# Input norm's bias through TensorE: bias row by mask row into PSUM, scaled rows by the identity added onto it

## The chip, the cores and the metric

The kernel runs on all 8 cores of one Trainium2 chip. No core talks to another: each computes the 64 output rows of its own chunk, from the rows up to them. The metric is the device time of the slowest core, in microseconds (us). All tensors are float32.

## What is computed

One layer of a hybrid encoder block: 16 learned rows are put ahead of 512 input rows of width 1024, and the whole is layer-normalised. Then come one input projection, sparse indexed attention beside an RWKV time mix, an output projection, a gated convolution FFN, and two more norms. The change touches only the first norm:

```python
def layer_norm(x, g, b, eps=LN_EPS):
    mu = jnp.mean(x, -1, keepdims=True)
    var = jnp.mean(jnp.square(x - mu), -1, keepdims=True)
    return (x - mu) * lax.rsqrt(var + eps) * g + b

h = jnp.concatenate([meta_b, x], axis=1)     # 16 + 512 rows of 1024
h = layer_norm(h, ln_in_g, ln_in_b)
p = h @ w_in[l]
```

## The kernel before

Every core works on T = 528 rows. A core with an earlier chunk has fewer real rows; the rest stand in front as zeros. Since a row of zeros would come out of the norm as the bias, the bias is multiplied by a mask that is 1 for real rows and 0 for the others (real_col, one value per row).

The rows come as 5 tiles of 78, 128, 128, 128 and 66 rows (ROWS), with rows on partitions. The projections need the norm's result turned round, 1024 columns on partitions in 8 blocks (KT_D) of 128, and split into a high and a low part (hT_hi, hT_lo), so that three products of the parts stand for one of float32.

Each engine has an order written out by hand and runs it in that order; semaphores join them.

- SP issues the loads: the tiles (xin), real_col, the mask distances, the first weights, then the parameter rows (par_rows).
- VectorE (DVE), per tile: statistics (L1183 to L1186), then centering and gain in one instruction (center_rows, L1190). Later low_in (L1195): what TensorE wrote, less its high part.
- GpSimd (POOL), per tile: rstd, variance to the power -1/2 (L741), and for tiles 0 to 3 the add of scaled rows and masked bias (L752, into h_tok). Then the low parts of weights 0 and 2 (low_part, L500).
- ScalarE (ACT), for tiles 0 to 3: the bias row times the mask column into h_tok (L919). For every tile: the centered rows times rstd (scaled, L910) and the evacuation of the turned tile to hT_hi (high_in, L915). Between them it makes high parts of weights (high_parts, L897).
- Tile 4, the core's own rows (h_own, which a residual needs later), gets its bias on VectorE (L1219).
- TensorE (PE), per tile: 8 transposes (L1645) into one of 4 PSUM slots. Then come two transposes of the parameter rows (L1650, L1651) and the projections (projection, through the helper mm at L1612): 48 matmuls of 264 columns for each block of 128 columns. The first needs the high and low parts of its weight and of tiles 0 to 2, its second half those of tiles 3 and 4.

run_in (L1608) issues float32 matmuls of mask by ident whose result nobody reads.

## Time and profile before

| | |
|---|---|
| median of 3 runs | 394.79 us (393.08 to 399.25) |
| the profiled execution | 391.03 us, span 389.3 us |
| spans of the 8 cores | 379.1 to 389.3 us; core 7 is the slowest and is the one shown |
| busy, share of the span | PE 326.1 us (84%), DVE 208.8 (54%), ACT 126.1 (32%), POOL 81.9 (21%) |
| chain that ended last | PE 42%, issue 24%, DVE 21%, DMA 4%, POOL 3%, ACT 3% |

PE is TensorE's matmuls and PEld its weight loads, which overlap them. A busy PE is not a PE at its peak, since matmuls are pipelined. The chain is followed back from the last instruction, at each step to what released it; "issue" is time in which the engine waited for nothing that the profile shows. The clock in a view of windows is the granted TensorE clock as a share of 2.4 GHz: 1.00 is 2.4 GHz, 0.50 is 1.2 GHz.

### The profile page before, as it was taken

What the parts mean: (1) busy time and instruction counts of PE and PEld (TensorE: products, weight loads), DVE (VectorE), ACT (ScalarE), POOL (GpSimd) and SP (SyncE); (2) the same over time, 40 slices, a digit from 0 to 9 for tenths busy, and PEclk for the clock granted to TensorE, in tenths of its full rate; (3) what the DMA queues carried; (4) which work ended last, traced back from release to release, by engine and by line L of the source; (5) the groups of instructions that cost most, each with busy time, mean ns of one, the idle gap of its engine ahead of it and who ended that gap; (6) DMA issues with size and microseconds to landing.
All of it is one profiled execution on the core that took longest, in us unless ns stands there. A gap on an engine that the chain in (4) does not pass through costs nothing.

```text
span 389.3 us, 7671 instructions; the slowest of 8 cores (379.1 to 389.3 us)
## 1 busy us (share of the span) xinstructions
PE 326.1 (84%) x3186; PEld 229.4 (59%) x3186; DVE 208.8 (54%) x368; ACT 126.1 (32%) x233; POOL 81.9 (21%) x150
## 2 busy tenths in 40 slices
PE   0148999997889998999259799997988899999991
PEld 0138999883279884867257588886835333344330
DVE  2899521389982289398989865452133204040303
ACT  1565255693052435443111446342300001211100
POOL 5779522005301088860000000000000100000001
PEclk9999999998989998699755599999589899999997
DMA  7952833001951400790597000699607979999001
GB/s 193 261 136 59 221 93 95 2 0 46 240 122 29 112 26 15 227 314 4 125 264 195 0 3 3 195 301 341 249 2 223 330 233 316 303 341 355 6 0 27
DMA packets 41238, 58.47 MB, mean 150 GB/s; under 512 B 13518, under 2 KB 27619, under 8 KB 41205
## 3 DMA queue, kind: packets, MB, share of 16 engines
q1 hardware_dynamic: 40565, 56.29, 48.3%
q10 hardware_dynamic: 640, 1.71, 1.8%
q8 instruction: 25, 0.41, 0.5%
q14 instruction: 8, 0.07, 0.1%
HBM read 56.13 MB, written 1.33 MB: 148 GB/s over the span
## 4 chain that ended last, share of the span: by engine, by line
PE 42%; issue 24%; DVE 21%; DMA 4%; POOL 3%; ACT 3%; POOLq 0%; DVEq 0%; SPq 0%
PE slot L1612 32%; PE slot L1733 3%; DVE SC L1307 3%; DMA xin<-x_rows 3%; DVE m L1304 3%; PE slot L1695 2%; DVE Xi L1400 2%; DVE ptmp L1398 2%; POOL h_tok L752 2%; PE slot L1820 2%; DMA w_raw<-w_in 2%; PE slot L1608 2%; DVE csig L1315 1%; POOL mv L741 1%; DVE TOK L1428 1%
## 5 line engine op out<-in xcount | busy, mean ns | idle before, releaser
L1612 PE MATMUL slot<-hT_hi,w_hi 128*128 128x264 f32 x176 | 52.5, 298 | 0.0
L1612 PE MATMUL slot<-hT_lo,w_hi 128*128 128x264 f32 x176 | 51.5, 293 | 0.0
L1612 PE MATMUL slot<-hT_hi,w_lo 128*128 128x264 f32 x176 | 51.5, 292 | 0.0
L872 POOL TENSOR_TENSOR row_rstd<-row_var,mhalf 128x2 f32<-128x2 f32 (+1 forms) x2 | 2.1, 1066 | 208.8 <-DVE row_var L1540 208.8
L1612 PEld LDWEIGHTS slot<-hT_hi,w_hi 128*128 128x128 f32 x176 | 34.7, 197 | 0.8 <-ACT csig L935 0.4
L1612 PEld LDWEIGHTS slot<-hT_lo,w_hi 128*128 128x128 f32 x176 | 34.8, 198 | 0.0
L1612 PEld LDWEIGHTS slot<-hT_hi,w_lo 128*128 128x128 f32 x176 | 34.7, 197 | 0.0
L1612 PE MATMUL slot<-TOK,N 32*32 32x64 f32 x352 | 20.4, 266 | 10.8 <-DMA N<-blocks_out 6.4
L1645 PE MATMUL slot<-ident,h_tok 128*128 128x128 f32 (+1 forms) x32 | 7.2, 406 | 25.2 <-POOL h_tok L752 25.2
L1612 PEld LDWEIGHTS slot<-TOK,N 32*32 32x32 f32 x352 | 17.2, 139 | 12.3 <-DMA N<-blocks_out 6.6
L500 DVE TENSOR_TENSOR w_lo<-w_raw,w_hi 128x1024 fp32r<-128x1024 f32 x9 | 13.3, 1480 | 17.7 <-ACT w_hi L897 17.6
L1645 PEld LDWEIGHTS slot<-ident,h_tok 128*128 128x128 f32 (+1 forms) x32 | 5.8, 224 | 26.2 <-issue 17.3
L1572 DVE TENSOR_TENSOR tap_terms<-gbuf,parT 128x512 f32<-128x512 f32 (+1 forms) x6 | 3.6, 644 | 32.8 <-ACT gbuf L1153 32.8
L1092 ACT ACTIVATE TOK<-slot 32x512 f32<-32x512 f32 x15 | 8.8, 589 | 34.1 <-PE slot L1612 34.0
L1608 PE MATMUL slot<-mask,ident 128*128 128x128 f32 x104 | 15.4, 299 | 3.0 <-DVE Z L1481 2.4
L1733 PE MATMUL slot<-w_raw,h_win 128*68 128x512 f32 (+1 forms) x32 | 14.3, 596 | 3.5 <-DVE Aa L1323 2.0
L967 ACT ACTIVATE praw<-slot,parT 128x528 f32<-128x528 f32 x9 | 6.3, 702 | 33.4 <-PE slot L1612 33.4
L897 ACT ACTIVATE w_hi<-w_raw 128x1024 fp32r<-128x1024 f32 x11 | 11.6, 1052 | 15.9 <-DMA w_raw<-w_in 15.9
L1608 PEld LDWEIGHTS slot<-mask,ident 128*128 128x128 f32 x104 | 13.8, 207 | 4.0 <-DVE Z L1481 2.5
L815 POOL TENSOR_TENSOR Aa<-Aa,Pp 128x576 f32<-128x576 f32 x4 | 7.3, 1813 | 27.6 <-ACT Pp L1051 19.4
L1526 DVE SCALAR_TENSOR_TENSOR hx<-hx,slot 128x768 f32<-128x768 f32 (+1 forms) x2 | 1.6, 822 | 20.4 <-PE slot L1695 14.6
L1304 DVE MAX8 m<-SC 66x8 f32<-66x528 f32 x17 | 12.0, 706 | 0.5
(361 smaller groups left out, 742.3 us busy)
## 6 DMA issues: line engine op xcount, KB each, us to landing
w_raw<-w_in SPq DMA_DIRECT2D x11, 512.0 KB, 6.3
raw_keys<-w_ffn_up SPq DMA_DIRECT2D x9, 512.0 KB, 9.1
raw_keys<-w_ffn_down SPq DMA_DIRECT2D x7, 512.0 KB, 10.9
raw_parts<-w_ffn_up SPq DMA_DIRECT2D x6, 384.0 KB, 11.8
w_raw<-w_in SPq DMA_DIRECT2D x8, 256.0 KB, 2.9
w_raw<-w_out SPq DMA_DIRECT2D x4, 512.0 KB, 7.1
raw_parts<-w_out SPq DMA_DIRECT2D x4, 512.0 KB, 11.7
raw_pair<-w_ffn_up SPq DMA_DIRECT2D x4, 512.0 KB, 15.9
```

The source lines that it names most:

```text
L500: eng.tensor_tensor(lo, raw_weights(u), hi, ALU.subtract).then_inc(s("low_pool" if u in POOL_UNITS else "low"), 1)
L752: pool.tensor_tensor(v, v, xin[0:ROWS[i], i, :], ALU.add).then_inc(s("normed"), 1)
L897: A(weight_parts(u)[0], raw_weights(u), ACT.Copy).then_inc(s("high"), 1)
L1092: last = A(of_all(rows, p, 1), by_head(job, rows), ACT.Copy)
L1304: then(V.max(best[:, 0, :], sc))
L1307: then(V.match_replace(sc, best[:, int(taken < 8), :], sc, TAKEN))
L1398: then(V.tensor_tensor(new, N3[:, j + 1:BLK, j:j + 1].to_broadcast([r, w, c]), X3[:, j:j + 1, 0:c].to_broadcast([r, w, c]), ALU.mult))
L1400: last = V.tensor_tensor(X3[:, j + 1:BLK, 0:c], X3[:, j + 1:BLK, 0:c], new, ALU.add)
L1608: pe.matmul(slot(job)[:, 0:P], ident[:, :], mask[:, :], start=True, stop=True)
L1612: last = pe.matmul(dst, a, b, start=n == 0, stop=n == len(pairs) - 1)
L1645: last = pe.transpose(slot(job)[:, P * k:P * k + r], token_rows(i)[:, P * k:P * (k + 1)], ident[0:r, 0:r])
L1733: last = pe.matmul(slot(job)[0:WB, cols], h_win[:, k, :], w[:, cols], start=k == 0, stop=k == KT_D - 1)
```

## The change

The bias no longer enters by an add of rows. For each tile TensorE first multiplies a piece of the bias row (1 by 128, the stationary operand) by the mask as a row (real_cols, 1 by the tile's rows, a new input). That opens the accumulation in the tile's PSUM slot. Then it multiplies the scaled rows by the identity, with accumulation, which turns them and adds them onto the bias. What were transposes are ordinary float32 matmuls now. The bias matmuls of tiles 0 to 3 stand ahead of all others on TensorE, those of tile 4 behind tile 3.

The adds on GpSimd, the bias rows on ScalarE and h_tok go. ScalarE's order is written anew. Tile 4's rows with bias (h_own), which only the residual now needs, are made on VectorE behind the low parts. The low part of tile 0 moves ahead of tile 4's statistics on VectorE. GpSimd's wait for tiles 3 and 4 to leave PSUM becomes a wait for all five.

```diff
@@ sp
                 if i == 2:
+                    sp.dma_start(real_cols[0:1, :], real_row).then_inc(s("real_in"), 16)
                     sp.dma_start(real_col[:, :], real).then_inc(s("real_in"), 16)
...
-            sp.wait_ge(s("normed_vector"), len(VECTOR_TILES))
+            sp.wait_ge(s("own_rows"), 1)
@@ pool
-            rstd(0, ROWS[0])
             for i in range(TILES):
-                if i + 1 < TILES:
-                    rstd(i + 1, ROWS[i + 1])
-                if i not in VECTOR_TILES:
-                    pool.wait_ge(s("biased"), sum(n not in VECTOR_TILES for n in range(i + 1)))
-                    pool.wait_ge(s("scaled"), i + 1)
-                    v = token_rows(i)
-                    pool.tensor_tensor(v, v, xin[0:ROWS[i], i, :], ALU.add).then_inc(s("normed"), 1)
+                rstd(i, ROWS[i])
             for u in POOL_UNITS[:RING - 1]:
                 low_part(pool, u)
-            for i in (LAST - 1, LAST):
+            for i in range(TILES):
                 evacuated(pool, f"hT{i}")
@@ act
-            act.wait_ge(s("gain_in1"), 16)
-            act.wait_ge(s("real_in"), 16)
...
-            for i in range(TILES):
-                if i not in VECTOR_TILES:
-                    A(token_rows(i), gain_in[0:ROWS[i], 1, :], ACT.Copy, scale=real_col[0:ROWS[i], i:i + 1]).then_inc(s("biased"), 1)
-                if i >= 3:
-                    high_in(i - 3)
-                scaled(i)
-            for i in range(2, TILES):
-                high_parts(i - 1)
-                high_in(i)
+            scaled(0)
+            for i in range(1, TILES):
+                scaled(i)
+                high_in(i - 1)
+                if i == 3:
+                    high_parts(1)
+            high_in(LAST)
+            high_parts(3)
@@ dve
                 center_rows(i)
+                if i == LAST - 1:
+                    low_in(0)
...
-            dve.wait_ge(s("gain_in1"), 16)
-            dve.wait_ge(s("real_in"), 16)
-            for i in range(TILES):
-                if 1 <= i <= len(VECTOR_TILES):
-
-                    n = VECTOR_TILES[i - 1]
-                    r = ROWS[n]
-                    dve.wait_ge(s("scaled"), n + 1)
-                    V.scalar_tensor_tensor(token_rows(n), gain_in[0:r, 1, :], real_col[0:r, n:n + 1], xin[0:r, n, :],
-                                           ALU.mult, ALU.add).then_inc(s("normed_vector"), 1)
+            for i in range(1, TILES):
                 low_in(i)
             low_parts(RING)
+            dve.wait_ge(s("gain_in1"), 16)
+            dve.wait_ge(s("real_in"), 32)
+            dve.wait_ge(s("scaled"), TILES)
+            V.scalar_tensor_tensor(h_own[0:WIN, :], gain_in[0:WIN, 1, :], real_col[0:WIN, LAST:LAST + 1], xin[0:WIN, LAST, :],
+                                   ALU.mult, ALU.add).then_inc(s("own_rows"), 1)
@@ pe
+            pe.wait_ge(s("gain_in1"), 16)
+            pe.wait_ge(s("real_in"), 32)
+
+            def input_bias(i):
+                begin(f"hT{i}")
+                for k in range(KT_D):
+                    pe.matmul(slot(f"hT{i}")[:, P * k:P * k + ROWS[i]], gain_in[0:1, 1, P * k:P * (k + 1)], real_cols[0:1, TCOLS[i]],
+                              start=k % 4 == 0, stop=False)
+
+            for i in range(NSLOT):
+                input_bias(i)
             for i in range(TILES):
                 job, r = f"hT{i}", ROWS[i]
-                begin(job)
-                if i in VECTOR_TILES:
-                    pe.wait_ge(s("normed_vector"), VECTOR_TILES.index(i) + 1)
-                else:
-                    pe.wait_ge(s("normed"), sum(n not in VECTOR_TILES for n in range(i + 1)))
+                if i >= NSLOT:
+                    input_bias(i)
+                pe.wait_ge(s("scaled"), i + 1)
                 for k in range(KT_D):
-                    last = pe.transpose(slot(job)[:, P * k:P * k + r], token_rows(i)[:, P * k:P * (k + 1)], ident[0:r, 0:r])
+                    last = pe.matmul(slot(job)[:, P * k:P * k + r], xin[0:r, i, P * k:P * (k + 1)], ident[0:r, 0:r], start=False, stop=k % 4 == 3)
                 end_job(last, job)
```

The order on TensorE up to the first projection matmul, before (128x78 is the shape written, x8 how often in a row):

```order
L1645 MATMUL slot<-ident,h_tok 128x78 x8
L1645 MATMUL slot<-ident,h_tok 128x128 x24
L1645 MATMUL slot<-ident,h_own 128x66 x8
L1650 MATMUL slot<-ident,par_rows 128x47
L1651 MATMUL slot<-ident,par_rows 128x88
```

The same place now, with what each waits for in brackets (a row without brackets waits for nothing):

```order
L1624 MATMUL slot<-real_cols,gain_in 128x78 [waits real_in,gain_in1,const]
L1624 MATMUL slot<-real_cols,gain_in 128x78 x7
L1624 MATMUL slot<-real_cols,gain_in 128x128 x24
L1635 MATMUL slot<-ident,xin 128x78 [waits scaled]
L1635 MATMUL slot<-ident,xin 128x78 x7
L1635 MATMUL slot<-ident,xin 128x128 [waits scaled]
...
L1624 MATMUL slot<-real_cols,gain_in 128x66 [waits slot0_emptied]
L1624 MATMUL slot<-real_cols,gain_in 128x66 x7
L1635 MATMUL slot<-ident,xin 128x66 [waits scaled]
L1635 MATMUL slot<-ident,xin 128x66 x7
L1640 MATMUL slot<-ident,par_rows 128x47 [waits par_in,slot1_emptied]
```

32 bias products now stand ahead of the first tile, and 8 more ahead of the last. Here a row is a product as the program writes it; in a trace a float32 product other than a transpose shows as two MATMULs.

The order on ScalarE, from the first tile to the last one's evacuation, before:

```order
L919 ACTIVATE h_tok<-gain_in,real_col 128x1024
L915 ACTIVATE hT_hi<-slot 128x8x78
L910 ACTIVATE xin<-xin,mv 128x1024
L915 ACTIVATE hT_hi<-slot 128x8x128
L910 ACTIVATE xin<-xin,mv 66x1024
L897 ACTIVATE w_hi<-w_raw 128x1024
L915 ACTIVATE hT_hi<-slot 128x8x128
L897 ACTIVATE w_hi<-w_raw 128x1024
L915 ACTIVATE hT_hi<-slot 128x8x128
L897 ACTIVATE w_hi<-w_raw 128x1024
L915 ACTIVATE hT_hi<-slot 128x8x66
```

And now:

```order
L894 ACTIVATE xin<-xin,mv 128x1024
L899 ACTIVATE hT_hi<-slot 128x8x78
L894 ACTIVATE xin<-xin,mv 128x1024
L899 ACTIVATE hT_hi<-slot 128x8x128
L894 ACTIVATE xin<-xin,mv 128x1024
L899 ACTIVATE hT_hi<-slot 128x8x128
L884 ACTIVATE w_hi<-w_raw 128x1024
L894 ACTIVATE xin<-xin,mv 66x1024
L899 ACTIVATE hT_hi<-slot 128x8x128
L899 ACTIVATE hT_hi<-slot 128x8x66
L884 ACTIVATE w_hi<-w_raw 128x1024 x2
```

Tile 3's scaling stands behind tile 1's evacuation, and tile 4's behind tile 2's evacuation and the first weight's high part.

The order on VectorE at tile 4, now. The first of these rows, the low part of tile 0, stood behind tile 4's centering before, and h_own (now L1202) right behind it:

```order
L1178 TENSOR_TENSOR hT_lo<-slot,hT_hi 128x8x78
L1166 BN_STATS stats<-xin 66x6
L1167 BN_STATS stats<-xin 66x6
L1168 BN_AGGR mv<-stats 66x2
L1169 TENSOR_SCALAR mv<-mv 66x1
L1173 SCALAR_TENSOR_TENSOR xin<-xin,mv,gain_in 66x1024
L1178 TENSOR_TENSOR hT_lo<-slot,hT_hi 128x8x128 x3
L1178 TENSOR_TENSOR hT_lo<-slot,hT_hi 128x8x66
L498 TENSOR_TENSOR w_lo<-w_raw,w_hi 128x1024
L1202 SCALAR_TENSOR_TENSOR h_own<-gain_in,real_col,xin 66x1024
```

The statistics of tile 4 now stand behind an operation that reads what TensorE writes for tile 0.

## Rows read from the trace of the kernel before

**Rows 1.** Chain that ended last, first 60 us: start us, us, what
```profile
28.08 2.33 POOL h_tok L752
30.45 2.85 PE slot L1645 x16
...
33.92 26.15 PE slot L1612 x192
```

**Rows 2.** Waits, first 62 us: us in total, times, longest us
```profile
PE slot L1645 <- POOL h_tok L752: 25.2, 4, 17.3
```

**Rows 3.** Timeline, first 36 us: start us, us, engine, line, operation, names, count
```profile
1.25 0.45 ACTq L878 DMA_DIRECT2D gain_in<-ln_in_b  x1
...
9.08 1.27 DVE L1190 SCALAR_TENSOR_TENSOR xin<-xin,mv,gain_in 78x1024 f32<-78x1024 f32 x1
...
12.17 1.15 ACT L919 ACTIVATE h_tok<-gain_in,real_col 78x1024 f32<-78x1024 f32 x1 [5.15 <-DMA real_col<-real]
...
15.98 5.07 DVE L1190 SCALAR_TENSOR_TENSOR xin<-xin,mv,gain_in 128x1024 f32<-128x1024 f32 x1
...
20.02 1.97 PE L1645 MATMUL slot<-ident,h_tok 128*128 128x128 f32 x8 [1.45 <-POOL h_tok L752]
...
23.18 0.67 ACT L915 ACTIVATE hT_hi<-slot 128x624 fp32r<-128x624 f32 x1
...
24.37 1.15 ACT L910 ACTIVATE xin<-xin,mv 128x1024 f32<-128x1024 f32 x1 [0.52 <-POOL mv L741]
...
25.42 1.01 ACT L915 ACTIVATE hT_hi<-slot 128x1024 fp32r<-128x1024 f32 x1
...
29.23 1.04 ACT L897 ACTIVATE w_hi<-w_raw 128x1024 fp32r<-128x1024 f32 x1
...
32.21 1.09 PE L1645 MATMUL slot<-ident,h_own 66*128 66x66 f32 x8
...
33.23 0.34 PE L1650 MATMUL slot<-ident,par_rows 47*128 47x47 f32 x1
...
34.51 2.39 POOL L500 TENSOR_TENSOR w_lo<-w_raw,w_hi 128x1024 fp32r<-128x1024 f32 x1 [0.79 <-ACT w_hi L897]
```

**Rows 4.** Windows: stretch, length, busy (count) of PE, PEld, DVE, ACT, POOL; clock, DMA
```profile
36.00:39.00 3.00, 3.00 (x16) 3.00 (x15) 3.00 (x2) 0.00 (x0) 3.00 (x2) 1.00 0.33 94
204.00:208.00 4.00, 3.68 (x80) 3.29 (x79) 3.63 (x8) 1.18 (x2) 0.00 (x0) 0.50 0.82 181
220.00:224.00 4.00, 4.00 (x32) 3.66 (x32) 2.93 (x5) 1.66 (x4) 0.00 (x0) 0.52 0.02 4
224.00:228.00 4.00, 4.00 (x83) 3.21 (x81) 2.06 (x6) 1.94 (x2) 0.00 (x0) 1.00 0.00 0
```

**Rows 5.** Timeline of PE, projection matmuls around 39 us
```profile
38.90 0.42 PE L1612 MATMUL slot<-hT_lo,w_hi 128*128 128x264 f32 x1
39.12 0.42 PE L1612 MATMUL slot<-hT_hi,w_lo 128*128 128x264 f32 x1
...
39.55 0.28 PE L1612 MATMUL slot<-hT_lo,w_hi 128*128 128x264 f32 x1
39.67 0.28 PE L1612 MATMUL slot<-hT_hi,w_lo 128*128 128x264 f32 x1
```

**Rows 6.** Timeline of PE, matmuls of fp32, later stages
```profile
106.67 1.95 PE L1608 MATMUL slot<-mask,ident 128*128 128x128 f32 x16
...
135.88 2.00 PE L1612 MATMUL slot<-aQ,wiq 128*128 128x66 f32 x16
...
154.25 3.68 PE L1612 MATMUL slot<-aQ,wuq 128*128 128x66 f32 x16
...
219.51 2.93 PE L1608 MATMUL slot<-mask,ident 128*128 128x128 f32 x12 [2.41 <-DVE Z L1481]
```

**Rows 7.** Line L878, the gain and bias rows of the input norm, issue to landing
```profile
DMA to landing us min/median/max: 8.0/9.3/10.6
```

**Rows 8.** Timeline of PE, 32 by 32 matmuls
```profile
204.06 1.92 PE L1612 MATMUL slot<-TOK,N 32*32 32x64 f32 x32
```

## What I expect of the change

> **What bounds the kernel now.** I read the chain that ended last first, over the first 60 us, since the change touches nothing later. Its last links before the projections are an add on GpSimd of 2.33 us (h_tok, L752, tile 3), the transposes of tiles 3 and 4 (L1645), and then 26.15 us of projection matmuls (L1612) without a gap [rows 1]. So the stage has a preparation part, up to 33.92 us on this core (core 7, the slowest), and a TensorE-bound part behind it. The view of waits names who holds the preparation: TensorE sat idle 25.2 us in four waits for that GpSimd add [rows 2]. The timeline shows what a tile costs. ScalarE's first bias row (L919) starts at 12.17, released by the mask column's DMA. ScalarE scales a tile in 1.15 us, and evacuates it in 0.67 (78 columns) or 1.01 us. Eight transposes of 128 columns take 1.97 us. GpSimd's adds also hurt VectorE: the centering of tile 2 (L1190) lasts 5.07 us instead of the 1.27 of tile 0, which has no add beside it [rows 3]. TensorE is nearly free here: five bursts of at most 1.97 us. That is the room the change spends.
>
> **TensorE's clock in this stretch.** The windows give a granted clock of 1.00 for 36:39 [rows 4], but successive projection matmuls of 264 columns start 0.22 us apart up to 39.12 and 0.12 us apart from 39.55 [rows 5]. 264 columns in 0.22 us are 1.2 GHz, so the 1.00 is not to be believed ahead of the rise at about 39.4; the spacing decides. Before the rise lay 5.4 us of dense full-array matmuls (from 33.92), and before those only short bursts of transposes. About 25 projection matmuls ran at the lower level and cost 25 x 0.10 = 2.5 us more than at the upper one.
>
> **What an added matmul costs.** A transpose of fp32 is one MATMUL. A matmul of fp32 is two: the run-in helper's 6 products appear as 12 MATMULs and its 8 products as 16 (L1608). A run of n is n - 1 spacings and the last one's own duration; for that I use the projections' 0.42 us at the lower and 0.28 at the upper level [rows 5]. The 12 take 2.93 us at 1.2 GHz: (2.93 - 0.42) / 11 = 0.228 us apart; the 16 take 1.95 at 2.4 GHz: 0.111. With only 66 moving columns nothing is saved: 16 MATMULs of aQ,wuq take 3.68 us at the lower level, 0.217 us apart, and of aQ,wiq 2.00 us at the upper, 0.115 [rows 6]. In the middle of each pair, 0.224 and 0.112, I take 16 x 0.224 = 3.6 us per tile and pass at 1.2 GHz, 1.8 us at 2.4 GHz, whatever the tile's rows. By the Trainium skill (TensorE: Matmul & The Clock Gate, section LDWEIGHTS) a weight load takes its columns at 1.2 per ns, 107 ns here. By that a MATMUL of 66 or 78 columns would be bound by its columns (0.11 and 0.13 us), and the sum below would be some 4 us smaller. The 66-column row says 0.217 us, and the measurement decides.
>
> **The change part by part.**
> - *Removed:* four bias rows on ScalarE (1.15 us each) and four adds on GpSimd (2.3 us each), and with them the blocking of VectorE. Without them tiles 0 to 3 are centered and scaled some microseconds sooner. This is the gain if TensorE is ready for them.
> - *Added on TensorE ahead of everything:* 4 tiles x 8 bias matmuls x 2 = 64 MATMULs with one contraction row. No row shows a one-row matmul. Bound from above: 0.224 us each. Bound from below: 0.11 us, for the eight 66-column transposes take 1.09 us, which is 0.10 us apart with 0.42 for the last, and 0.14 each with nothing for it [rows 3]. I take the upper one: its row is the same kind of instruction with the same 128 weight columns, while the lower one's is a transpose. They wait for the bias row (issued at 1.25, landing 10.6 us later [rows 3, 7]) and for both mask DMAs, about 12.3 us with one more small DMA in the queue. 12.3 + 64 x 0.224 = 26.6 us.
> - *Does the bias run raise the clock?* The nearest row is 32x32 matmuls (TOK,N), 32 in 1.92 us back to back from 204.06 [rows 8]: TensorE was busy 3.68 of 4 us and the granted clock stayed 0.50 [rows 4]. One row of 128 fills even less of the array, so I take no rise.
> - *Transposes become matmuls:* per tile 3.6 us in place of 1.97. Tile 0: 26.6 to 30.2. Tile 1: 30.2 to 33.8. Full-array matmuls do raise the clock: the run-in that began at 219.51 [rows 6] sat at 0.50, and 220:224 averages 0.52, 224:228 1.00 [rows 4], so the rise came at about 223.8, 4.3 us after it began; in the projections it was 5.4. Tile 0's matmuls are 78 by 128 and half idle, so I count from between its start and tile 1's: rise between 31 and 35.6, taken at 34.
> - *From there at 2.4 GHz, and in ScalarE's new order:* tile 2 33.8 to 35.6. ScalarE evacuates tile 1 (33.8 to 34.8) and only then scales tile 3 (to 35.95), so tile 3 runs 35.95 to 37.75. ScalarE evacuates tile 2 (37.0), makes the first weight's high part (1.04 us, 38.0) and only then scales tile 4 (39.15); tile 4's own bias matmuls lie beside that, 37.75 to 39.55. Tile 4's identity matmuls end at 41.35, the two parameter transposes (33.23 to 33.92 before, half of that at the upper level) at 41.7. GpSimd's low part takes 2.39 us from 38.0 [rows 3], done at 40.4, hidden. Projections start at 41.8.
> - *Moved:* VectorE's low part of tile 0 stands ahead of tile 4's statistics and so waits for TensorE until about 31; the statistics, centering and power then end near 35, ahead of the 38.0 at which ScalarE can scale: hidden by ScalarE's queue. SP issues one more DMA (0.4 us) ahead of tiles 2 to 4: hidden, as TensorE takes tile 2 only at 33.8. h_own is built after the low parts; its readers are residual DMAs far later, and the queue behind it on VectorE has until the first projection ends, 5.9 us after its start. Even a few microseconds late there stay inside the 5.9 us that each projection takes TensorE.
>
> **Sum.** Start of the projections 41.8 instead of 33.9 is +7.9 us; they run at 2.4 GHz from the first, -2.5 us. Net +5.4 us. With the rise at 31 the same steps give a start of 40.3, +3.9; with 35.6 a start of 42.3, +5.9. Behind it all engines wait on products of one another, so I let the delay through whole. The profiled execution took 391.0 us (span 389.3 plus 1.7); 391.0 + 5.4 = 396.4. It stands 1.0% below the median of 394.8, so on the median's scale 400.
>
> **Rivals.**
> - *The clock is up during the bias run* (this ends on the other side, faster). The Trainium skill (same page, Part 1: The HAM clock gate, What's actually happening) says that the clock follows how busy the engine has been, which a back-to-back run is. Rise after 5 us, 17.2: 22 MATMULs slow, 42 at 0.112, end at 21.9; tiles 0 to 2 end at 23.7, 25.5, 27.3; tile 3 is scaled at 27.7 and ends 29.5; tile 4 is scaled at 30.9, its matmuls end at 33.1, projections from 33.5: -0.4 - 2.5 = -2.9 us, 392 on the median's scale. For it: it is uninterrupted work. Against it: the 32x32 run [rows 8] and the 0.50 beside it [rows 4]. 14%. It decides if the run at 0.112 begins before 20 us.
> - *A one-row matmul costs 0.11 us.* Bias run ends at 19.3, tile 1 at 26.5, rise near 27, start near 34: -2.4 us, 392. 8%.
> - *The clock comes late or falls again.* The bias matmuls of tile 4 and its 66-row matmuls fill little of the array, so the level may be lost just ahead of the projections: they then run slow as before, +2.5, in all +7.9 us, 403. If no rise comes ahead of the projections at all, tiles 2 to 4 cost 4 x 3.6 from 33.8, start 48.9, +15 us, 410. For it: the same rows that speak against the first rival. Against it: tiles 1 to 3 are 11 us of full-array work. 18%.
> - *The forecast itself*, +3.9 to +5.9: 60%; its own range is 397 to 402.
>
> **How the numbers follow.** 2% of the median is 7.9 us, about what a measurement of this kernel can tell from no change. Slower by over 2%: most of the third rival (15) and the upper tail of the forecast if later stages add to it (8), 0.23. Faster by over 2%: both cheap cases together, or much more let through from the freed engines, 0.04. Within: 0.73. The range of 391 to 405 takes in both faster rivals at 392 and the late clock at 403, and leaves out the +15.
>
> **What would show it.** In the changed kernel's timeline: the bias MATMULs (L1624) in one run from about 12.3 to 26.6 at 0.22 us spacing (0.11 before 20 us: first rival; 0.11 from the first one: second). GpSimd without adds and no centering over 2 us. Identity matmuls (L1635) x16 per tile, 3.6 us then 1.8. The first projection at about 41.8 with 0.12 us spacing at once; 0.22 means the third rival. The forecast is wrong if the first projection starts before 36.4, where start and clock balance.

## The result, and the profile after

The changed kernel takes 398.01 us in the median of four runs (397.81 to 400.46), the kernel before 395.12 beside it (393.08 to 399.25). The ratio is 1.0125, with a 95% interval of 1.0084 to 1.0167: slower, by about 4.9 us, and by less than 2%. Ratios come from undisturbed runs alone, and where too few of a kernel's runs were, none is given. Forecast were 400.0 us and +5.4 us.

The page of the changed kernel, first lines: span, and busy time of each engine.

```profile
span 396.5 us, 7898 instructions; the slowest of 8 cores (385.1 to 396.5 us)
...
PE 346.7 (87%) x3306; PEld 251.4 (63%) x3306; DVE 204.1 (51%) x368; ACT 121.9 (31%) x229; POOL 73.0 (18%) x146
...
PE 47%; issue 23%; DVE 18%; DMA 5%; ACT 5%; SPq 0%; POOL 0%; POOLq 0%; DVEq 0%
```

GpSimd has lost 9 us, ScalarE 4 and VectorE 5; TensorE has gained 21. GpSimd had 3% of the chain and now has none. The chain of the changed kernel, first 70 us (start us, us, what), answers to [rows 1]:

```profile
2.14 8.76 DMA real_col<-real
10.90 0.14 issue
11.04 13.99 PE slot L1624 x64
25.02 9.25 PE slot L1635 x48
34.27 0.03 issue
34.30 2.05 PE slot L1635 x16
36.35 1.93 PE slot L1624 x16
38.27 2.40 PE slot L1635 x16
40.67 0.27 PE slot L1640
40.94 0.34 PE slot L1641
41.27 28.78 PE slot L1593 x217
```

From 11.04 on every link is TensorE. L1624 is the bias, L1635 the identity, L1593 the projections. In the waits of the first 68 us the order of [rows 2] is turned round: ScalarE waits for TensorE, not TensorE for GpSimd.

```profile
ACT hT_hi L899 <- PE slot L1635: 18.5, 3, 14.2
DVE hT_lo L1178 <- ACT hT_hi L899: 15.0, 5, 10.3
...
PE slot L1624 <- DMA real_col<-real: 11.0, 1, 11.0
...
ACT praw L950 <- DVE still L1217: 7.6, 1, 7.6
```

Timeline of the changed kernel, 9 to 50 us, answering to [rows 3] and [rows 5]:

```profile
11.04 13.99 PE L1624 MATMUL slot<-real_cols,gain_in 1*128 1x78 f32 x64 [11.04 <-DMA real_col<-real]
...
14.75 1.28 DVE L1173 SCALAR_TENSOR_TENSOR xin<-xin,mv,gain_in 128x1024 f32<-128x1024 f32 x1
...
24.95 11.40 PE L1635 MATMUL slot<-ident,xin 78*128 78x78 f32 x64
...
36.18 1.14 ACT L894 ACTIVATE xin<-xin,mv 66x1024 f32<-66x1024 f32 x1
36.28 2.00 PE L1624 MATMUL slot<-real_cols,gain_in 1*128 1x66 f32 x16
...
38.20 2.47 PE L1635 MATMUL slot<-ident,xin 66*128 66x66 f32 x16
...
41.36 0.42 PE L1593 MATMUL slot<-hT_lo,w_hi 128*128 128x264 f32 x1
41.58 0.42 PE L1593 MATMUL slot<-hT_hi,w_lo 128*128 128x264 f32 x1
```

64 bias MATMULs take 13.99 us: 0.216 us apiece, the spacing of 1.2 GHz. The identity matmuls of tiles 0 to 3 follow without a pause. Tile 4's bias MATMULs run at 2.4 GHz (16 in 2.00 us), but the first projections are 0.22 us apart again: the clock has fallen. The windows of cores 3 and 0 show where (stretch, length, busy and count of PE, PEld, DVE, ACT, POOL, granted clock, DMA share, GB/s):

```profile
core 3: us, PE busy (x) PEld busy (x) DVE busy (x) ACT busy (x) POOL busy (x), PEclk, DMA share, GB/s
...
36.00:40.00 4.00, 4.00 (x34) 3.81 (x33) 1.82 (x2) 2.22 (x3) 2.35 (x1) 0.94 0.03 4
40.00:44.00 4.00, 4.00 (x19) 3.79 (x19) 2.41 (x3) 2.68 (x4) 0.71 (x1) 0.50 0.43 127
44.00:48.00 4.00, 4.00 (x26) 4.00 (x26) 4.00 (x2) 0.00 (x0) 4.00 (x3) 0.70 0.85 268
```

```profile
core 0: us, PE busy (x) PEld busy (x) DVE busy (x) ACT busy (x) POOL busy (x), PEclk, DMA share, GB/s
...
36.00:40.00 4.00, 4.00 (x35) 3.81 (x35) 1.23 (x1) 1.80 (x4) 1.66 (x1) 1.00 0.28 72
40.00:44.00 4.00, 4.00 (x35) 4.00 (x34) 3.75 (x3) 2.05 (x3) 2.04 (x1) 1.00 0.33 90
```

TensorE is busy throughout on both. Core 3 has 19 MATMULs in 40:44, core 0 has 35. Six of the eight cores (1 to 6) lose the clock between 39.3 and 41.5 us and have it back between 42.7 and 48.4; cores 0 and 7 keep it.

The eight cores' means of four landmarks show how the delay travels. "First projection" is the first MATMUL that reads hT_hi, "decays" the first that reads wad.

| mean of 8 cores, us | before | after | difference |
|---|---|---|---|
| first projection | 33.7 | 41.6 | +7.9 |
| decays, behind the projections | 72.0 | 79.4 | +7.3 |
| state products (TOK,N) | 164.2 | 170.3 | +6.1 |
| end of the span | 385.0 | 391.0 | +6.0 |

### The profile page after: what moved, and what is told of

Read it like the earlier page. It is cut to its first block, busy times and chain, and to the rows that moved or that the text cites. A ratio compares the mean times of both kernels' runs of the same rounds, so it can differ in the third digit from the quotient of the medians.

```text
span 396.5 us, 7898 instructions; the slowest of 8 cores (385.1 to 396.5 us)
## 1 busy us (share of the span) xinstructions
PE 346.7 (87%) x3306; PEld 251.4 (63%) x3306; DVE 204.1 (51%) x368; ACT 121.9 (31%) x229; POOL 73.0 (18%) x146
## 4 chain that ended last, share of the span: by engine, by line
PE 47%; issue 23%; DVE 18%; DMA 5%; ACT 5%; SPq 0%; POOL 0%; POOLq 0%; DVEq 0%
PE slot L1593 32%; PE slot L1624 4%; PE slot L1635 3%; DVE SC L1288 3%; DMA w_raw<-w_in 3%; DVE m L1285 2%; PE slot L1685 2%; DMA real_col<-real 2%; DVE Xi L1381 2%; DVE ptmp L1379 2%; PE slot L1723 2%; PE slot L1589 2%; PE slot L1810 2%; DVE TOK L1409 1%; DVE kiT L1255 1%
## 5 line engine op out<-in xcount | busy, mean ns | idle before, releaser
L1593 PE MATMUL slot<-hT_hi,w_hi 128*128 128x264 f32 x176 | 52.8, 300 | 0.0
L1593 PE MATMUL slot<-hT_lo,w_hi 128*128 128x264 f32 x176 | 51.8, 295 | 0.0
L1593 PE MATMUL slot<-hT_hi,w_lo 128*128 128x264 f32 x176 | 51.8, 294 | 0.0
L1593 PEld LDWEIGHTS slot<-hT_hi,w_hi 128*128 128x128 f32 x176 | 35.2, 200 | 0.6 <-ACT csig L918 0.4
L1593 PEld LDWEIGHTS slot<-hT_lo,w_hi 128*128 128x128 f32 x176 | 35.1, 200 | 0.0
L1593 PEld LDWEIGHTS slot<-hT_hi,w_lo 128*128 128x128 f32 x176 | 35.1, 199 | 0.0
L1593 PE MATMUL slot<-TOK,N 32*32 32x64 f32 x352 | 20.5, 266 | 11.0 <-DMA N<-blocks_out 7.3
L1624 PE MATMUL slot<-real_cols,gain_in 1*128 1x128 f32 (+2 forms) x80 | 16.0, 389 | 11.0 <-DMA real_col<-real 11.0
L1593 PEld LDWEIGHTS slot<-TOK,N 32*32 32x32 f32 x352 | 17.1, 139 | 12.5 <-DMA N<-blocks_out 7.5
L1624 PEld LDWEIGHTS slot<-real_cols,gain_in 1*128 1x128 f32 x80 | 15.6, 299 | 11.1 <-issue 11.0
L498 DVE TENSOR_TENSOR w_lo<-w_raw,w_hi 128x1024 fp32r<-128x1024 f32 x9 | 11.3, 1258 | 17.6 <-ACT w_hi L884 17.5
L950 ACT ACTIVATE praw<-slot,parT 128x528 f32<-128x528 f32 x9 | 6.3, 701 | 33.2 <-PE slot L1593 25.6
L1635 PE MATMUL slot<-ident,xin 128*128 128x128 f32 (+2 forms) x80 | 13.8, 352 | 0.0
L1635 PEld LDWEIGHTS slot<-ident,xin 128*128 128x128 f32 (+2 forms) x80 | 13.3, 262 | 0.5 <-issue 0.2
L1178 DVE TENSOR_TENSOR hT_lo<-slot,hT_hi 128x1024 fp32r<-128x1024 f32 (+2 forms) x5 | 5.2, 1038 | 15.0 <-ACT hT_hi L899 15.0
## 6 DMA issues: line engine op xcount, KB each, us to landing
raw_pair<-w_ffn_up SPq DMA_DIRECT2D x4, 512.0 KB, 15.8
```

What stands on the lines that cost most here:

```text
L498: eng.tensor_tensor(lo, raw_weights(u), hi, ALU.subtract).then_inc(s("low_pool" if u in POOL_UNITS else "low"), 1)
L1593: last = pe.matmul(dst, a, b, start=n == 0, stop=n == len(pairs) - 1)
L1624: pe.matmul(slot(f"hT{i}")[:, P * k:P * k + ROWS[i]], gain_in[0:1, 1, P * k:P * (k + 1)], real_cols[0:1, TCOLS[i]], start=k % 4 == 0, stop ...
L1635: last = pe.matmul(slot(job)[:, P * k:P * k + r], xin[0:r, i, P * k:P * (k + 1)], ident[0:r, 0:r], start=False, stop=k % 4 == 3)
```

## Experiments

Theory: the time of the change is TensorE's own queue. The bias run stands ahead of the first identity matmul, and a one-row run does not bring the clock up. Rivals: the two-pass identity matmuls cost as much as the bias; the delay is not what counts, but the clock in the projections.

**The bias left out.** The output lacks the input norm's bias.

```diff
-            for i in range(NSLOT):
-                input_bias(i)
...
-    ... xin[0:r, i, P * k:P * (k + 1)], ident[0:r, 0:r], start=False, stop=k % 4 == 3)
+    ... xin[0:r, i, P * k:P * (k + 1)], ident[0:r, 0:r], start=True, stop=True)
```

> The changed kernel without the bias matmuls: the identity matmuls open the accumulation themselves (the bias is left out of the norm's result for the projections; h_own keeps it). My theory, that the 64 leading one-row MATMULs (13.99 us in the changed kernel's trace) and tile 4's 16 stand in full on the path: the first projection starts at 28 to 29 us instead of about 41, and the whole is 10 to 13 us faster than the changed kernel, 0.975 to 0.99 of before. Rival, that the identity matmuls with ScalarE's new order are the cost and the bias run mostly lies beside the loads: first projection at 36 or later, at most 5 us gained. The bias run ends 11 us after the first tile was scaled, so I expect the first.

Measured: the first projection starts at 26.0 to 29.8 us, 14.0 us sooner in the mean than in the changed kernel and 6.0 us sooner than in the kernel before. The bias matmuls are all of the late start. What the change removes and reorders is worth those 6.0 us, as long as nothing takes their place. Even without a bias run five of the eight cores lost the clock again at 24.8 to 29.8 us, around tile 4's identity matmuls and the first projections. The whole did not follow: 394.51 us in the median (392.19 to 398.84) against 396.84 for the kernel before, where 0.975 to 0.99 was expected. No ratio can be given, and the range of its runs takes in the median beside it. The gain reaches the product GT on the mean core (198.4 us against 207.7), is gone at att_in (277.1 against 277.5), and the mean core ends at 388.7 us, 3.7 later than before. Windows of this kernel, core 0, and of the kernel before, core 7:

```profile
240.00:285.00 45.00, 44.05 (x479) 36.38 (x480) 10.94 (x29) 9.51 (x33) 0.00 (x0) 0.54 0.62 197
```

```profile
240.00:285.00 45.00, 42.17 (x680) 34.49 (x679) 15.25 (x37) 15.03 (x45) 0.00 (x0) 0.85 0.72 235
```

TensorE is busy in both, but at a granted 0.54 instead of 0.85, and it issues 479 MATMULs instead of 680. On seven of eight cores the clock fell at 236 to 248 us and stayed at 0.50 for 37 to 41 us. In the kernel before it falls at 264 to 272 us, for 10 to 14 us. That stretch, and not the front, is where the gain went. What made it longer isn't shown: the two runs below that start earliest and latest speak against the start as its cause.

**Transposes besides.** Again without the bias, and with single-pass transposes in place of the identity matmuls.

```diff
-    last = pe.matmul(..., ident[0:r, 0:r], start=True, stop=True)
+    last = pe.transpose(slot(job)[:, P * k:P * k + r], xin[0:r, i, P * k:P * (k + 1)], ident[0:r, 0:r])
```

> As e1_no_bias (bias left out), and the identity matmuls are transposes again, one MATMUL each. It prices the step from transposes to float32 matmuls by itself, and shows what the freed GpSimd and VectorE are worth when TensorE costs nothing. My theory: without the bias run TensorE waits for scaled tiles, so 3.6 against 1.8 us a tile hides mostly; first projection 0 to 2 us earlier than in e1_no_bias, but it starts at 1.2 GHz since transposes leave the clock down, so the whole is within 2 us of e1_no_bias. Rival, that the doubled identity work is itself on the path: 4 us or more below e1_no_bias.

Measured: 391.79 us, ratio 0.9848 (0.9802 to 0.9894), which is 2.7 us under the run without the bias and so decides neither for the theory (within 2) nor for the rival (4 or more). The first projection comes 1.2 us sooner still (26.4 in the mean, 27.7 without the transposes), but the clock rises only at 28.5 to 33.2 us instead of 17.9 to 23.0, and the decays come at 65.5 us against 65.0. Two passes cost the front nothing net: what they take from the tiles they give back in clock. In the later stage only three of eight cores sat at 0.50 for 20 to 31 us, the others for at most 10, though this kernel's projections start earliest of all.

**128 contraction rows.** The mask row's tile is zeroed, so rows 1 to 127 add nothing and the result is the same.

```diff
+                    sp.wait_ge(s("cols_zero"), 1)
                     sp.dma_start(real_cols[0:1, :], real_row).then_inc(s("real_in"), 16)
...
+            V.memset(real_cols[:, :], 0.0).then_inc(s("cols_zero"), 1)
...
-    ... gain_in[0:1, 1, P * k:P * (k + 1)], real_cols[0:1, TCOLS[i]],
+    ... gain_in[0:P, 1, P * k:P * (k + 1)], real_cols[0:P, TCOLS[i]],
```

> All bias matmuls with 128 contraction rows instead of one: the bias row stands on all partitions anyway, the mask row is padded with 127 rows of zeros, so the result is the same. Number, columns and order of MATMULs are unchanged. My theory, that the clock follows how much of the array is at work: the rise comes 4 to 6 us into the bias run (about 16 us), the run takes about 9 instead of 14 us, the identity matmuls run at 0.11 us from the first, the clock is not lost again before the projections; first projection near 32 to 33 us, the whole 6 to 9 us faster than the changed kernel, about 0.99 of before. Rival, that it follows whether TensorE is issuing at all, or that rows of zeros do not count: bias run 14 us, as the changed kernel, 1.0125 of before.

Measured: 390.86 us, ratio 0.9843 (0.9803 to 0.9883), under both kernels. The clock rose on all cores at 17.1 to 19.5 us, inside the bias run, and was not lost before the projections. They start at 33.6 us in the mean instead of 41.6, and the decays come at 69.9. The bias run starts where it did (11.7 us in the mean, against 11.8), so the zeroing doesn't delay it. MATMULs of PE in stretches of 2 us, this kernel's core 4, whose bias run starts at 13.01 (busy, count, clock, DMA share, GB/s):

```profile
16.00:18.00 2.00, 2.00 (x11) 1.00 1.13 224
18.00:20.00 2.00, 2.00 (x14) 1.00 1.09 245
20.00:22.00 2.00, 2.00 (x20) 1.00 0.83 206
```

The changed kernel, core 3, 7 to 11 us into its run:

```profile
18.00:20.00 2.00, 2.00 (x11) 1.00 0.76 211
20.00:22.00 2.00, 2.00 (x11) 1.00 0.17 47
```

Instruction, count and busy share are the same up to the rise; only the number of rows differs. (The 1.00 ahead of a trace's first change of clock is not to be believed, as the spacing shows.)

**128 rows for tile 4 alone.**

```diff
+    ... gain_in[0:(P if i == LAST else 1), ...], real_cols[0:(P if i == LAST else 1), TCOLS[i]],
```

> Only tile 4's 16 bias MATMULs have 128 rows (zeros in 127 of them), those of tiles 0 to 3 keep one row. In the changed kernel's trace six of eight cores lose the clock between tile 4's matmuls and the projections and run the first of these at 0.22 us. If tile 4's one-row matmuls cause that, these cores keep 2.4 GHz, their fifth projection ends 2 to 4 us sooner and the whole is 2 to 4 us faster than the changed kernel, about 1.005 of before. If the 66-row identity matmuls behind them suffice to lose it, nothing changes: 1.0125 of before.

Measured: 400.02 us, ratio 1.0077 (1.0033 to 1.0122). Two cores of eight lose the clock ahead of the projections instead of six, and the first projection starts at 40.8 us. So tile 4's one-row run takes part in the loss, but isn't all of it: two cores lose the clock without it, as five did without any bias run. What that is worth to the whole stays within the two intervals.

**32 rows.** As the third experiment, with 32 rows.

> All bias matmuls with 32 contraction rows in place of one, 31 of them zero, behind the constants as in the changed kernel. Theory A (the clock follows how much of the array the rows take): 32 rows are a quarter of it, so the rise comes late or not at all inside the bias run, at 25 to 35 us as with one row, and the first projection starts at 39 to 42 us. Rival B (any number of rows above one will do, or it is the zeros): the rise comes at 17 to 20 us as with 128 rows, and the first projection starts at 32.5 to 35 us. The length of a MATMUL is 0.216 us before the rise by either.

Measured: 397.59 us in one run. The 64 MATMULs take 13.99 us, the clock rises at 31.8 to 35.6 us, seven of eight cores lose it again, and the first projection starts at 42.0 us in the mean: as with one row. So 31 rows of zeros don't raise it where 127 did: neither zeros as such nor "more than one row" is enough.

**An early bias run, with 128 rows and with one.** The bias row and the mask row come by two small transfers issued first on ScalarE's queue, and TensorE waits for those alone.

```diff
+            act.dma_start(bias_in[0:1, :], ln_in_b...).then_inc(s("bias_rows"), 16)
+            act.dma_start(real_cols[0:1, :], real_row).then_inc(s("bias_rows"), 16)
...
-            pe.wait_ge(s("const"), N_CONST)
-            pe.wait_ge(s("gain_in1"), 16)
-            pe.wait_ge(s("real_in"), 32)
+            pe.wait_ge(s("bias_rows"), 32)
```

> The bias row gets a tile of its own, which comes with the row of real columns by two small transfers issued first on ScalarE's queue, and TensorE starts the bias matmuls on them alone, before it waits for the constants and the gains; all of them have 128 contraction rows, of which 127 are zero. Theory A (the bias run costs what it takes from the scaled tiles, and its rows of the array bring the clock up): the run starts at 3 to 6 us, the clock rises some 6 us later as with 128 rows after the constants (17.1 to 19.5 us for a start of about 11), the run is over by 14 to 18 us, and the first projection starts at 27 to 30 us in place of 33.7 before and 33.6 with the 128 rows behind the constants. Rival B (the early rise is not kept, since TensorE then waits for the scaled tiles): the clock falls again before tile 1's identity matmuls and the first projections run at 0.22 us apiece. For the whole: if the later stages let the gain through, 4 to 6 us under the variant with 128 rows, a ratio to the kernel before of 0.970 to 0.978. Rival C (the clock falls back in the stage after the state products, as where the bias was left out): the ratio stays at 0.98 to 0.99, with a granted clock near 0.5 between 240 and 285 us.

Measured with 128 rows: 384.79 us in the median, the lowest of all, ratio 0.9827 (0.9725 to 0.993), which doesn't set it apart from the 0.9843 above. The clock rose at 14.6 to 17.0 us and was kept up to the projections on all cores, so rival B falls. The ratio lies where rival C put it (0.98 to 0.99) and above theory A's 0.970 to 0.978, which its interval takes in; rival C's reason isn't there, since between 240 and 285 us the clock sat at 0.50 for only 7 to 14 us, as before. On the mean core the gain grew on its way, from 3.9 us at the decays (68.2) to 6.9 at the end (378.1). But the run started at 8.3 to 10.1 us, not 3 to 6, and the first projection at 31.8, not 27 to 30. The timeline of core 0 says why:

```profile
8.47 10.77 PE L1626 MATMUL slot<-real_cols,bias_in 128*128 128x78 f32 x64 [8.47 <-DMA real_cols<-real_row]
...
14.66 1.28 DVE L1176 SCALAR_TENSOR_TENSOR xin<-xin,mv,gain_in 78x1024 f32<-78x1024 f32 x1 [8.43 <-DMA gain_in<-ln_in_g]
```

The mask row landed only at 8.47; ScalarE issued it at 3.16, since it waits for the zeroing first. The gain row, which let the changed kernel's first centering start at 7.84, is issued at 3.42 instead of 0.81, and the first centering waits for it until 14.66. The scaled tiles became late in their turn.

> The same early start with one contraction row. Theory A: 64 MATMULs at 0.216 us from 3 to 6 us on, over by 17 to 20 us; the clock does not rise in them; the identity matmuls of tile 0 start at 17 to 20 us at 0.22 us apiece, and the first projection at 29 to 32 us. The clock rises in the identity matmuls, at 24 to 32 us, and may fall again behind tile 4, as in the changed kernel. Theory 'the time of the change is only the bias run's length ahead of the scaled tiles': the whole falls by the shift of the first projection against the changed kernel (41.6 us), 10 to 12 us, to a ratio of 0.985 to 0.99 to the kernel before. Rival: the whole hardly follows, and the ratio stays at 0.995 to 1.005, as the variant without the bias had (394.5 us against 396.8), because the later stage's clock takes the gain.

Measured with one row, and nothing zeroed: 392.88 us, ratio 0.9979 (0.993 to 1.0028). The bias run (it starts at 4.1 to 5.7 us and ends at 18.2 to 19.7) had no rise in it, the identity matmuls brought it at 24.8 to 28.6, and all eight cores lost it again at 31.6 to 35.4. The first projection starts at 35.2 us, not 29 to 32: from the end of the bias run to there it takes some 16 us, as in the changed kernel. Taking 6.4 us off the start took 5.9 off the decays (73.4) and 6.2 off the end (384.8 against 391.0): here the delay ahead of the projections passes through to the end, which the forecast had assumed. The ratio is the rival's (0.995 to 1.005) and not its reason: the whole follows, by a shift half as large as expected.

This run also says what made the gain row late in the one with 128 rows. It has the same two transfers ahead of the gain row and no zeroing to wait for, so it issues the gain row at 1.61. Its first centering starts at 9.1 us in the mean, against 14.4 with 128 rows and 8.0 in the changed kernel (row of core 0):

```profile
8.98 1.28 DVE L1175 SCALAR_TENSOR_TENSOR xin<-xin,mv,gain_in 78x1024 f32<-78x1024 f32 x1 [2.39 <-DMA gain_in<-ln_in_g]
```

So 5.3 of the 6.4 us come with the wait for the zeroing, and 1.1 with the two small transfers. The wait issues the gain row 1.8 us later, behind the loads of all five tiles (the last at 3.14).

**The kernel before, with idle products.** What is the early clock worth without the change? Products on a tile of their own whose results are overwritten, ahead of the transposes; first 64 products of zeros, then 8 per tile.

```diff
+                for n in range(WARM if i == 0 else WARM // 8):
+                    pe.matmul(slot(job)[:, 0:ROWS[0]], warm[:, :], warm[:, 0:ROWS[0]], start=True, stop=True)
```

> The kernel before the change, its additions and transposes as they were, with matmuls on a zeroed tile (128 rows by 128 weight columns by 78) whose result is overwritten: 64 ahead of tile 0's transposes and 8 ahead of each later tile's, in the time in which TensorE waits there for GpSimd. Theory (what the variants with 128 rows gain is the early clock, not the removed additions): the clock rises in the first 64 and holds through the transposes, the first projection stays within 1 us of 33.7 us, the projections run at 2.4 GHz from the first, and the decay matmuls come at 69 to 70.5 us against 72.0; ratio 0.983 to 0.992, like the bias matmuls with 128 rows behind the constants. Rival (the gain is the shorter chain without GpSimd's additions and a bias that is free beside it): the clock rises but the ratio stays at 0.993 to 1.002, and only the change with 128 rows gets under it.

This one was sized wrongly: a product of float32 is two MATMULs, so 64 products are 128 of them, and they stood in the way: 415.07 us, ratio 1.0548 (1.043 to 1.0666). It told something else (timeline of core 7):

```profile
6.83 27.59 PE L1647 MATMUL slot<-warm 128*128 128x78 f32 x128 [6.83 <-POOL headsT L706]
34.22 1.25 PE L1653 MATMUL slot<-ident,h_tok 78*128 78x78 f32 x8
```

27.59 us of unbroken matmuls with 128 rows, 0.216 us apiece to the last, and no rise. The rise came at 40 to 47 us, in the transposes and what lay between them. Rows alone are not it. And in the later stage all eight cores sat at 0.50 for 24 to 38 us, though these projections start latest of all (49.2 us in the mean).

> The changed kernel with 128 contraction rows in all bias matmuls, as measured before at 0.9843 [0.9803, 0.9883], on the same chip as the kernel before with idle matmuls, so that the two stand against the same runs of the kernel before. If the early clock is all of its gain, the two ratios agree within 0.005; if dropping GpSimd's additions counts too, this one is lower by 0.005 or more. First projection 32.4 to 35 us, decay matmuls 69 to 71 us.

128 rows again: 391.17 us, ratio 0.9902 (0.9856 to 0.9948), which overlaps the 0.9843 of before; first projection 33.6 us and decays 70.2. It was to be compared with the idle products, which had stood in the way, so that comparison says nothing.

> The kernel before the change with idle products on a tile of 128 rows of which row 0 holds ones and the others zero: 32 products (64 MATMULs) ahead of tile 0's transposes and 4 (8 MATMULs) ahead of each later tile's. The run with 64 and 8 products of a tile that was zero throughout came out at 128 MATMULs of 0.216 us from 6.8 to 34.2 us with no rise of the clock in them. Theory A (the rise needs rows that carry something down the array, as the bias run with 128 rows did): the clock rises at 12 to 15 us, the run is over by 17 to 18 us, before the first normed tile is there, the first projection stays within 1.5 us of 33.7 us and runs at 2.4 GHz, and the decay matmuls come at 69 to 71 us against 72.0; ratio 0.984 to 0.993, so that most of what 128 rows gained over the kernel before is the clock and not the removed additions. Rival B (something else brought the clock up, and idle products never do): the run takes 13.8 us, to 20.7 us, the clock rises at 30 us or later, and the ratio is 1.00 to 1.01.

> The same with the tile zero throughout, and nothing else changed. Theory A (zero operands in both do not raise the clock, whatever the number of rows): 64 MATMULs at 0.216 us from 6.8 to 20.7 us, no rise before 28 us, first projection 35 to 38 us. Rival C (the number of rows alone decides, and the long run of zero products stayed low for another reason): the clock rises at 12 to 15 us, as in the run beside it.

With half the products no expectation held whole. The clock did not rise within either run of 64 idle MATMULs, against theory A (ones) and rival C (zeros), but it rose sooner than rival B (30 us) and the theory for the zeros (28 us) had it. Row 0 of ones or all zero, the 64 MATMULs take 13.94 us, and the clock rises at 24.7 to 26.2 us (ones) and 25.2 to 27.3 us (zeros), behind the start of the transposes at 20.6 and some 9 us or more ahead of the kernel before (35.9 to 39.5). No ratio can be given for either: the medians are 400.53 us (ones) and 393.9 (zeros), against 394.91, and settle nothing. The front, though, is as far as with the change and 128 rows: with ones first projection at 33.6 us, decays at 70.4, though three cores lost the clock again for a while. Against the 72.0 of the kernel before, idle products alone thus give 1.6 us at the decays, and the change with 128 rows 1.9 to 2.1. And with ones the mean of the cores ends at 383.6 us, before the 384.7 of 128 rows. Yet the slowest core ends at 392.1. Windows of core 7, the slowest, and core 6, the fastest, of the kernel with ones:

```profile
260.00:284.00 24.00, 24.00 (x273) 22.03 (x272) 5.47 (x17) 4.64 (x19) 0.00 (x0) 0.51 0.70 256
```

```profile
260.00:284.00 24.00, 20.67 (x204) 11.97 (x199) 5.87 (x13) 4.22 (x13) 0.00 (x0) 0.86 0.51 161
```

Core 7 spends 24 us at a granted 0.51 with TensorE never idle, core 6 is at 0.86 and has idle time left. Two cores of eight (2 and 7) had such a stretch, and the metric is the slowest.

> The kernel before the change with the early bias run of 128 rows as idle products: row 0 of the weights holds the bias (another 128 values for each chunk), row 0 of the columns holds ones, rows 1 to 127 are zero, the results are overwritten; 32 products ahead of tile 0's transposes, 4 ahead of each later tile's. With the same counts and rows but a tile of zeros, or with one row of ones, the clock had not risen in the 64 MATMULs (6.8 to 20.7 us) and rose at 24.7 to 27.3 us. Theory D (the rise needs values that change along the array's rows: the bias in 128 rows did it, constant or zero values don't): the run starts at about 8 us, the clock rises some 6 us later, at 13 to 16 us, it is over by 19 us, the first projection starts within 1.5 us of 33.7 us and runs at 2.4 GHz. Then the whole tells what the clock alone is worth: decay matmuls at 69 to 71 us against 72.0, ratio 0.983 to 0.993, beside 0.983 of the early bias run inside the change. Rival E (the values don't matter; what brought the clock up in the changed kernel with 128 rows is something else, as the writing of open accumulations): no rise before 24 us, as in the two runs before, and a ratio of 0.995 to 1.015.

With the bias in row 0: 398.1 us, ratio 1.0159 (1.0017 to 1.0302). Rival E's first half holds: 64 MATMULs at 0.216 us, and no rise before 26 us on any core. What else brought the clock up, it names only by example. Theory D, that values must change along the rows, falls. The whole says little of the clock, since the gain row is issued at 2.9 to 3.0 us instead of 0.8, behind a zeroing and one more transfer. That moved the first centering to 13.35 us (core 6, row below) from 9.08 [rows 3], and the first projection to 39.3.

```profile
13.35 1.28 DVE L1198 SCALAR_TENSOR_TENSOR xin<-xin,mv,gain_in 78x1024 f32<-78x1024 f32 x1 [7.45 <-DMA gain_in<-ln_in_g]
```

What stays open: runs that kept the clock down are one or 32 rows with 78 and 128 columns, and 128 rows with 78 columns. The run that raised it has 128 rows, 16 MATMULs of 78 columns and then 48 of 128, and on each core the rise came behind the 78-column ones (e.g. at 19.5 us for a run from 13.0). What sets the two apart was not tried further: idle products with the very shapes of the bias run are missing. So is a run that tells the columns from the other difference, that the bias matmuls leave their accumulations open.

## Why the prediction held, and where it missed

- **Start of the bias run.** Forecast 12.3 us; 10.0 to 13.6 on the eight cores, 11.8 in the mean. It waited for the mask's transfer, as said. Right, within half a microsecond.
- **Price of a one-row MATMUL.** Forecast 0.224 us, the upper bound; measured 0.216. The row of 66-column matmuls was the right one to follow [rows 6]. The load rule that the forecast set against it (the Trainium skill, TensorE: Matmul & The Clock Gate, section LDWEIGHTS) is not borne out: the changed kernel's run begins with 78-column MATMULs, and 11 or 12 of them fall in every 2 us of it from its start. The second rival falls.
- **No rise in the bias run.** Right: 13.99 us of it without one. The first rival rested on a rule of the Trainium skill (TensorE: Matmul & The Clock Gate, Part 1: The HAM clock gate, What's actually happening) by which busy time releases the clock. Busy time alone didn't do it here: not in 13.99 us with one row or 32, nor in 27.59 us with 128 rows by 78 columns.
- **The rise.** Forecast between 31 and 35.6; measured 30.5 to 34.7. Right, but for one core half a microsecond ahead.
- **Tiles 2 to 4 and ScalarE's order.** Forecast gaps of tiles 3 and 4 waiting to be scaled. On the slowest core there is none: tile 3's matmuls end at 36.35, tile 4's bias starts at once. Both were scaled some 1.8 us sooner than written, since tile 1 was evacuated at 32.2, not 33.8. The start came to 41.6 in the mean, forecast 41.8: +7.9 us, as forecast. That it fits so closely is partly luck: the bias run ended 0.8 us sooner than written (25.8 in the mean), and the way from there took 0.6 us more (15.8 for 15.2).
- **"They run at 2.4 GHz from the first, -2.5 us."** This step failed. Six cores lost the clock around tile 4's one-row and 66-row matmuls, as the third rival had it. Of its reason, that these fill little of the array, only a part is shown: with 128 rows for tile 4's bias two cores still lost it, and without any bias run five, where TensorE also stood idle ahead of tile 4 (1.4 us on core 0). The projections took 37.8 us in the mean against 38.4 before, a gain of 0.6. On the two cores that kept the clock they took 36.4 us, so the term was worth 2.0 us rather than 2.5 where it applied. At the decays the delay was +7.3, near the third rival's +7.9.
- **"I let the delay through whole."** Not quite: +7.3 at the decays became +6.1 at the state products and +6.0 at the end. Where the 1.3 us went wasn't settled. It offsets most of the 1.9 us by which the step above was off, and so +5.4 was close to +6.0 of the mean core and to the measured 4.9 of the ratio: that is luck, not the mechanism. Nor does the step hold in general. The early run with one row let the shift through (5.9 us at the decays, 6.2 at the end), the run without the bias didn't (14.4 us at the decays against the changed kernel, 2.3 at the end).
- **What was called hidden.** h_own ran at 43.44 for 3.40 us, and ScalarE waited 7.6 us for VectorE's next operation; the chain of TensorE's projections (28.78 us, 217 MATMULs) has no gap there. VectorE's centerings are all 1.27 or 1.28 us, GpSimd has no adds. Right, and with no effect, since TensorE ends last.

The change gives the front back 6.0 us (the run without the bias) and puts 14.0 us of TensorE ahead of the projections for it. The 128-row form takes 8.1 of these back by the clock alone.

## What to carry to other kernels

Moving a bias into a matmul isn't free because TensorE looks idle: price the MATMULs at the clock that they'll run at, two for a float32 product whatever its columns. If a run stands ahead of the bound engine's main work, try it with its operands padded by zero rows to the full 128; here that cost nothing and changed 1.0125 into 0.984 to 0.990. Before letting a queue wait, be it for two short zeroings, look at what stands behind it and what gets ahead meanwhile: here 1.8 us of later issue cost the gain row 5.3 us. And follow a gain to the end on all cores, since a later stage's clock can take it from one or two cores in eight, and the slowest is the one that counts.

## What was not expected of the hardware

- The same run of bias matmuls at the same busy time saw the clock rise 5 to 8 us after its start with 128 rows, and not in 14 us with 1 or 32. Idle products of 128 rows by 78 columns did not raise it in 27.6 us either.
- It fell at 39.3 to 41.5 us while TensorE was busy 4.00 of 4 us.
- Between 236 and 304 us it sat at 0.50 in stretches of 3 to 14 us on some cores and of 20 to 41 on others, within one kernel too; nothing here says what decides it, and how early the projections start doesn't do it alone.
- In six of the variants' traces (the first four experiments, the long idle run and 128 rows again) the granted clock stands at a third level, 0.8125, for stretches of up to 16.5 us, most of them behind 300 us. All six come from two of the chips used. The traces from the others have none of it, nor has either kernel's own, so it isn't shown to be the kernels' doing. It also blurs a comparison of late stages between these traces and those of the two kernels.
